# Convolution taps on TensorE between the attention scores, and two normalising statistics by Sqrt and reciprocal

## The chip, the cores and the metric

The kernel runs on one core of one Trainium2 chip. The metric is the time of one execution in device microseconds; of several runs the median is told. The core has five engines with a queue each: TensorE (PE; PEld is its weight load), VectorE (DVE), ScalarE (ACT), GpSimd (POOL) and SyncE (SP), which issues the loads. They wait for one another by semaphores: `wait_ge(s, n)` holds the engine's queue until `s` has reached `n`, and everything behind it on that engine waits too.

## The reference

Two layers over 256 positions of width 1024. Only the middle of the first layer is touched by the change:

```python
z = rms_norm(x) @ ab_w_in
q, k, v, u = split(z)
a = diff_attention(q, k, v)      # 4 heads, two score maps each, causal softmax
#   weights = probs[0] - lam * probs[1];  o = weights @ v
#   a = o * rsqrt(mean(o * o) + 1e-6) * subln_gain * (1 - lam_init)
c = conformer_conv(u)            # g = val * sigmoid(gate), 512 channels
#   y = causal depthwise convolution of g, 31 taps, + bias
#   8 groups of 64 channels: (y - mean) * rsqrt(var + 1e-6) * gain + bias, then silu
x = x + concat(a, c) @ ab_w_out
x = x + swiglu(rms_norm(x))
```

The second layer is a gated linear recurrence (HGRN2) and a top-2-of-8 mixture of experts, which takes two thirds of the time.

## The kernel before

Weights come in units of 1 MB: SyncE loads one into one of six `raw` slots, ScalarE writes its high half (`split_high`, L277), VectorE its low half (`split_low`, L282), and TensorE multiplies in three products (high by high, high by low, low by high; L1327 to L1329). Every engine runs its own list of instructions, in program order; the order of the work is written out by hand, and the semaphores alone tie the lists together.

In the first layer, after the input projection, the lists are these.

- **TensorE** makes the score products for six PSUM banks (L1439 to L1450: two banks of four products of 128 columns, four banks of two products of 256, each contracted over 64 rows, each followed by a masking product in bf16). Then `conv_part(0)` (L1461) makes 15 taps of one convolution channel group as products with diagonal matrices (L1457), accumulated in bank 0. Then it turns the softmax weights (L1464 to L1466), multiplies them by the values (L1472, L1474), takes the mean of the squares (L1486), makes the 15 taps of the other channel group (`conv_part(1)`, L1487), and after VectorE's `c_sum` the group means (L1490). Four output units follow (`ab_out_unit`, L1497 to L1500): units 0 and 1 take the attention's half, units 2 and 3 the convolution's. The group variances (L1495) stand in the middle of unit 0.
- **VectorE** finds the row maxima (`row_max`, L610) and mixes the weights (`weights`, L625), with its own taps between them (`conv_taps`, L576), the last eight steps (16 instructions) behind the second `weights`. Then come, in this order: the scaled attention output (L643), its low halves (L647), the sum of VectorE's and TensorE's taps (L651, `c_sum`), the split of a weight unit, the subtraction of the group means (L657), the product with the inverse deviation (L661), another split, and the low halves of the convolution's result (L665).
- **ScalarE** takes the exponentials (L1085) and scales them (L1092), then loads a function table by a dummy instruction (`table(ACT.Ln)`, L1101, executed at L994), copies the turned weights (L1104), squares the output (L1108), and calls `inv_rms` (L1030): Ln of the mean for both banks (L1036), then exp(-x/2) in place (L1039). The same helper makes the group norm's inverse deviations (L1119). Silu follows.

The inverse deviation thus reaches VectorE as `a_rs` and `g_rs`, set by ScalarE's Exp. `a_ln` and `g_ln` are set by its Ln.

Of the kernel before, what the change touches and what calls it, by code (L numbers as in the profile page):

```python
# [24 lines left out]
T = 256  # L25
# [48 lines left out]
def build(nc, A, out):  # L74
    with ExitStack() as ctx:
# [76 lines left out]
        def diag(n):  # L152

            return diag_a[:, n, :] if n < 16 else diag_b[:, n - 16, :]
# [315 lines left out]
        def _(dve):  # L470
# [168 lines left out]
            conv_taps(1, 8, TAPS - PE_TAPS)  # L639
            dve.wait_ge(sub_g, 1)  # L640
            for b in range(2):
                dve.wait_ge(a_rs, b + 1)
                dve.scalar_tensor_tensor(out=q_raw[:, b, :], in0=bank[:, 6 + b, :], scalar=par[:, C_SUB:C_SUB + 1], in1=rs[:, b, :],  # L643
                                         op0=ALU.mult, op1=ALU.mult).then_inc(a_of, 1)
# [9 lines left out]
            for b in range(2):  # L654
                dve.wait_ge(g_m, b + 1)
                v = conv_y[:, 2 * b:2 * b + 2, :]
                dve.tensor_tensor(v, v, bank[:, 2 + b, :].rearrange("p (a t) -> p a t", a=2), ALU.subtract).then_inc(g_c, 1)  # L657
            for b in range(2):
                dve.wait_ge(g_rs, b + 1)
                v = conv_y[:, 2 * b:2 * b + 2, :]  # L660
                dve.tensor_tensor(v, v, rs[:, b, :].rearrange("p (a t) -> p a t", a=2), ALU.mult).then_inc(g_n, 1)  # L661
# [319 lines left out]
        def _(act):  # L981
# [10 lines left out]
            def table(func):  # L992

                act.activation(warm[:, tables[0]:tables[0] + 1], eps[:], func)  # L994
                tables[0] += 1
# [43 lines left out]
                    act.activation(dst(i), dst(i), ACT.Exp, scale=-0.5).then_inc(rs_sem, 1)  # L1039


            norm_sums(0)
            split_high(act, 0)
            norm_high(0, C_MIX)
# [53 lines left out]
            numerators(4)  # L1098
            numerators(5)
            scaled(1, p_1)  # L1100
            table(ACT.Ln)  # L1101
            for h in range(HEADS):
                act.wait_ge(a_t, h + 1)
                act.activation(w_t[:, h, :], bank[:, 2 + h, 0:384], ACT.Copy).then_inc(a_wt, 1)  # L1104
# [1 line left out]
            for b in range(2):  # L1106
                act.wait_ge(a_o, b + 1)
                act.activation(sq[:, b, :], bank[:, 6 + b, :], ACT.Square).then_inc(a_sq, 1)  # L1108
            inv_rms(0, 2, lambda b: bank[:, 4 + b, :], lambda b: rs[:, b, :], a_ms, a_ln, a_rs, lambda b: (q_n, 4))
            for b in range(2):  # L1110
                act.wait_ge(a_of, b + 1)
                act.activation(h_h[:, 2 * b:2 * b + 2, :], q_raw[:, b, :].rearrange("p (a t) -> p a t", a=2), ACT.Copy).then_inc(a_h, 1)
            table(ACT.Ln)

            for b in range(2):
                act.wait_ge(g_c, b + 1)
                act.wait_ge(a_ms, b + 1)
                act.activation(sq[:, b, :].rearrange("p (a t) -> p a t", a=2), conv_y[:, 2 * b:2 * b + 2, :], ACT.Square).then_inc(g_sq, 1)
            inv_rms(0, 2, lambda b: bank[:, 2 + b, :], lambda b: rs[:, b, :], g_v, g_ln, g_rs, lambda b: (a_of, b + 1))  # L1119
            table(ACT.Silu)  # L1120
            for b in range(2):
                act.wait_ge(g_n, b + 1)
# [201 lines left out]
        def _(pe):  # L1324
# [98 lines left out]
            def qk_mean(i):  # L1423

                pe.wait_ge(qk_sq, i + 1)
                pe.matmul(bank[:, 4 + i, :], mean_64[:], sq[:, i % 2, :], start=True, stop=True).then_inc(qk_ms, 1)

            for u in range(N_AB_IN):
                if u in free:
                    pe.wait_ge(*free[u])  # L1430
                if u < 8:
                    unit_to_features(u, AB_BANK[u], norm=0 if u == 0 else None)
                else:
                    unit_to_tokens(u, AB_BANK[u], (lambda: qk_mean(3)) if u == 8 else None)
                if 5 <= u <= 7:
                    qk_mean(u - 5)
            pe.wait_ge(q_n, 4)
            pe.wait_ge(qk_ln, 4)
            for b in range(6):  # L1439
                qt = 0 if b < 2 else 1  # L1440
                c = b if b < 2 else (b - 2) // 2
                n, w = (4, P) if qt == 0 else (2, T)
                rows = slice(HD * c, HD * (c + 1))
                for g in range(n):
                    h = g if qt == 0 else 2 * ((b - 2) % 2) + g
                    pe.matmul(bank[:, 2 + b, g * w:(g + 1) * w], q_t[rows, h, qt * P:(qt + 1) * P], k_t[rows, h, 0:w],
                              start=True, stop=False, skip_group_check=True)
                    last = pe.matmul(bank[:, 2 + b, g * w + qt * P:g * w + (qt + 1) * P], ident_b[:], mask_b[:], start=False, stop=True,
                                     skip_group_check=True)
                last.then_inc(s_sc, 1)  # L1450
            pe.wait_ge(v_cp, 1)

            def conv_part(c):
                pe.wait_ge(c_diag, (c + 1) * PE_TAPS)
                for k in range(PE_TAPS):
                    first = TAPS - PE_TAPS + k
                    last = pe.matmul(bank[:, 0, c * T:(c + 1) * T], diag(c * PE_TAPS + k), conv_in[:, 2 + c, first:first + T],  # L1457
                                     start=k == 0, stop=k == PE_TAPS - 1, skip_group_check=True)
                return last

            conv_part(0)  # L1461
            for h in range(HEADS):
                pe.wait_ge(s_w, 4 + h + 1)
                pe.transpose(bank[:, 2 + h, 0:P], p_0[:, 0, h, :], ident[:])  # L1464
# [19 lines left out]
            for b in range(2):  # L1484
                pe.wait_ge(a_sq, b + 1)
                pe.matmul(bank[:, 4 + b, :], mean_all[:], sq[:, b, :], start=True, stop=True).then_inc(a_ms, 1)  # L1486
            conv_part(1).then_inc(c_pe, 1)  # L1487
            pe.wait_ge(c_sum, 1)
            for b in range(2):
                pe.matmul(bank[:, 2 + b, :], mean_64[:], conv_y[:, 2 * b:2 * b + 2, :], start=True, stop=True).then_inc(g_m, 1)  # L1490
# [297 lines left out]
```

## Time and profile before

| | before |
|---|---|
| median of 3 runs | 1529.62 us (1529.46 to 1531.52) |
| the profiled execution | 1534.49 us |
| its span, first to last instruction | 1532.4 us |
| TensorE matmul busy | 1493.6 us (97%) |
| TensorE weight load busy | 1275.8 us (83%) |
| VectorE busy | 1199.6 us (78%) |
| ScalarE busy | 994.0 us (65%) |
| mean granted TensorE clock | 0.991 |

A busy share is an average over stages with different limits; the stretch that the change touches lies between 82 and 141 us of the span. A timeline row gives the start in us from the start of the span, the length in us, the engine, the line, the operation, what it writes and reads, the size, and how many instructions were merged into the row; in brackets stands how long the engine was idle before it and what ended the wait. A granted clock of 1.00 is 2.4 GHz, 0.50 is 1.2 GHz.

### The profile page before, as it was taken

Reading aid. Unit: us, or ns where it says so; the run is one execution under the profiler, and the core shown is the slowest. Engines: PE = TensorE matmul, PEld = TensorE weight load, DVE = VectorE, ACT = ScalarE, POOL = GpSimd, SP = SyncE. Lnnn points to the kernel's source line nnn. Section 1 sums busy time; section 2 is a strip of 40 time slices with the busy share of each in tenths; the row PEclk is TensorE's granted clock in tenths of the full one; section 3 lists DMA queues with packets and bytes.
Section 4 is the critical chain, followed back from the end, with each engine's and each line's share of the span. In section 5 each row is a group of like instructions: output and inputs, shape, how many; then the busy total and the mean of one; then the engine's idle time right before and its main releaser. Section 6 shows DMA issues by size and latency. Waiting matters only on the chain.

```text
span 1532.4 us, 20418 instructions
## 1 busy us (share of the span) xinstructions
PE 1493.6 (97%) x8227; PEld 1275.8 (83%) x8227; DVE 1199.6 (78%) x1037; ACT 994.0 (65%) x856; POOL 109.0 (7%) x188
## 2 busy tenths in 40 slices
PE   6999999999999889999999999999999999999998
PEld 6977999989998678888888888888888888888886
DVE  5966544457375788898888889889989889888897
ACT  4557444356544667776777777777777677777774
POOL 7202500000134000000000000000000000000000
PEclk9979999999999999999999999999999999999999
DMA  9503555546520269999999999999999999999994
GB/s 309 170 24 110 192 192 183 181 157 193 178 99 2 96 230 389 348 370 346 357 375 364 347 363 361 367 349 371 357 346 373 353 350 369 349 355 374 358 367 162
DMA packets 205335, 426.75 MB, mean 278 GB/s; under 512 B 6737, under 2 KB 56074, under 8 KB 205242
## 3 DMA queue, kind: packets, MB, share of 16 engines
q1 hardware_dynamic: 204880, 424.78, 77.1%
q8 instruction: 61, 1.00, 0.3%
q0 software_dynamic: 320, 0.69, 0.2%
q14 instruction: 32, 0.26, 0.0%
q10 hardware_dynamic: 42, 0.01, 0.0%
HBM read 424.41 MB, written 1.05 MB: 278 GB/s over the span
## 4 chain that ended last, share of the span: by engine, by line
PE 68%; DVE 2%; ACT 1%; issue 0%; DVEq 0%; ACTq 0%
PE bank L1327 20%; PE bank L1329 20%; PE bank L1328 20%; PE bank L1581 2%; PE bank L1686 2%; PE bank L1657 2%; PE bank L1562 0%; PE bank L1563 0%; PE bank L1669 0%; PE bank L1670 0%; DVE w_l L282 0%; PE bank L1594 0%; ACT L994 0%; PE bank L1604 0%; DVE x L879 0%
## 5 line engine op out<-in xcount | busy, mean ns | idle before, releaser
L282 DVE TENSOR_TENSOR w_l<-raw,w_h 128x2048 fp32r<-128x2048 f32 x403 | 921.5, 2290 | 228.3 <-ACT w_h L277 227.1
L277 ACT ACTIVATE w_h<-raw 128x2048 fp32r<-128x2048 f32 x403 | 772.5, 1918 | 373.0 <-PE bank L1329 369.1
L1327 PE MATMUL bank<-w_h,hs_h 128*128 128x512 f32 x896 | 355.0, 396 | 2.2 <-DVE hs_l L889 1.4
L1329 PE MATMUL bank<-w_h,hs_l 128*128 128x512 f32 x896 | 349.6, 390 | 0.0
L1328 PE MATMUL bank<-w_l,hs_h 128*128 128x512 f32 x896 | 349.1, 390 | 0.0
L1327 PE MATMUL bank<-h_h,w_h 128*128 128x256 f32 x672 | 193.1, 287 | 7.4 <-DVE h_l L532 7.4
L1327 PEld LDWEIGHTS bank<-w_h,hs_h 128*128 128x128 f32 x896 | 168.3, 188 | 35.8 <-DVE hs_l L889 1.6
L1329 PEld LDWEIGHTS bank<-w_h,hs_l 128*128 128x128 f32 x896 | 168.2, 188 | 35.9
L1328 PEld LDWEIGHTS bank<-w_l,hs_h 128*128 128x128 f32 x896 | 168.5, 188 | 33.3
L1328 PE MATMUL bank<-h_l,w_h 128*128 128x256 f32 x672 | 191.3, 285 | 0.0
L1329 PE MATMUL bank<-h_h,w_l 128*128 128x256 f32 x672 | 191.2, 285 | 0.0
L1327 PE MATMUL bank<-w_h,ma_h 128*128 128x512 f32 x448 | 175.7, 392 | 0.0
L1329 PE MATMUL bank<-w_h,ma_l 128*128 128x512 f32 x448 | 174.4, 389 | 0.0
L1328 PE MATMUL bank<-w_l,ma_h 128*128 128x512 f32 x448 | 174.3, 389 | 0.0
L1327 PEld LDWEIGHTS bank<-h_h,w_h 128*128 128x128 f32 x672 | 130.1, 194 | 9.3 <-issue 8.7
L1328 PEld LDWEIGHTS bank<-h_l,w_h 128*128 128x128 f32 x672 | 130.1, 194 | 1.0 <-issue 0.7
L1329 PEld LDWEIGHTS bank<-h_h,w_l 128*128 128x128 f32 x672 | 130.1, 194 | 0.0
L1327 PEld LDWEIGHTS bank<-w_h,ma_h 128*128 128x128 f32 x448 | 84.1, 188 | 21.9 <-issue 4.9
L1329 PEld LDWEIGHTS bank<-w_h,ma_l 128*128 128x128 f32 x448 | 84.1, 188 | 17.7
L1328 PEld LDWEIGHTS bank<-w_l,ma_h 128*128 128x128 f32 x448 | 84.1, 188 | 17.0
L1327 PE MATMUL bank<-w_h,h_h 128*128 128x256 f32 (+1 forms) x160 | 53.9, 337 | 1.7 <-DVE h_l L795 1.7
L1329 PE MATMUL bank<-w_h,h_l 128*128 128x256 f32 (+1 forms) x160 | 52.1, 325 | 0.0
(273 smaller groups left out, 1395.7 us busy)
## 6 DMA issues: line engine op xcount, KB each, us to landing
raw<-in_moe_w_in SPq DMA_DIRECT2D x224, 1024.0 KB, 6.0
raw<-in_moe_w_out SPq DMA_DIRECT2D x112, 1024.0 KB, 5.7
raw<-in_ffn_w_in SPq DMA_DIRECT2D x22, 1024.0 KB, 5.0
raw<-in_hgrn_w_in SPq DMA_DIRECT2D x16, 1024.0 KB, 5.2
raw<-in_ffn_w_out SPq DMA_DIRECT2D x11, 1024.0 KB, 4.8
raw<-in_ab_w_in SPq DMA_DIRECT2D x10, 1024.0 KB, 10.9
raw<-in_ab_w_out SPq DMA_DIRECT2D x4, 1024.0 KB, 4.8
raw<-in_hgrn_w_out SPq DMA_DIRECT2D x4, 1024.0 KB, 5.0
```

Source lines behind the costliest of these rows:

```text
L277: act.activation(w_h[:, u0 % S, :], raw[:, u0 % R, :], ACT.Copy).then_inc(w_high, 1)
L282: eng.tensor_tensor(w_l[:, u0 % S, :], raw[:, u0 % R, :], w_h[:, u0 % S, :], ALU.subtract).then_inc(w_low, 1)
L1327: pe.matmul(o, a_high, b_high, start=start, stop=False, skip_group_check=True)
L1328: pe.matmul(o, a_high, b_low, start=False, stop=False, skip_group_check=True)
L1329: return pe.matmul(o, a_low, b_high, start=False, stop=stop, skip_group_check=True)
L1581: last = pe.matmul(bank[:, b, v], dk[:, g % 2, v], dq[:, g % 2, v], start=True, stop=True)
L1657: last = pe.matmul(bank[:, 5 + i, c * P:(c + 1) * P], x_b[:, part, tt, f], sel[:, b, tt, :], start=tt == 0 and part == 0, stop=tt == 1 and ...
L1686: last = pe.transpose(bank[:, 2, c * P:(c + 1) * P], m_act[:, c * P:(c + 1) * P], ident[:])
```

## The change

Three things are edited.

- On TensorE, the taps move. `conv_part` takes a range of taps. After each score product of the second bank one tap of channel group 0 is issued, after each of the four wide banks' products another one (12 taps in all), then the last three taps of group 0 and the first seven of group 1, all ahead of the turning of the weights. Of group 1 only eight taps stay where all 15 stood.
- On ScalarE, both calls of `inv_rms` in the first layer's middle become `roots`: Sqrt of the mean plus epsilon into `rs`, which sets `a_ln` or `g_ln`. The Exp is gone, the first dummy loads the table of Sqrt, and the second `table(ACT.Ln)` is gone.
- On VectorE, two `reciprocal` of `rs` in place (128x512 each, one for each bank) are put ahead of the scaled output, and two ahead of the product with the inverse deviation. They wait for `a_ln` and `g_ln` and set `a_rs` and `g_rs`.

```diff
@@ -639,6 +639,9 @@
             conv_taps(1, 8, TAPS - PE_TAPS)
             dve.wait_ge(sub_g, 1)
             for b in range(2):
+                dve.wait_ge(a_ln, b + 1)
+                dve.reciprocal(rs[:, b, :], rs[:, b, :]).then_inc(a_rs, 1)
+            for b in range(2):
                 dve.wait_ge(a_rs, b + 1)
                 dve.scalar_tensor_tensor(out=q_raw[:, b, :], in0=bank[:, 6 + b, :], scalar=par[:, C_SUB:C_SUB + 1], in1=rs[:, b, :],
                                          op0=ALU.mult, op1=ALU.mult).then_inc(a_of, 1)
@@ -655,6 +658,9 @@
                 dve.wait_ge(g_m, b + 1)
                 v = conv_y[:, 2 * b:2 * b + 2, :]
                 dve.tensor_tensor(v, v, bank[:, 2 + b, :].rearrange("p (a t) -> p a t", a=2), ALU.subtract).then_inc(g_c, 1)
+            for b in range(2):
+                dve.wait_ge(g_ln, b + 1)
+                dve.reciprocal(rs[:, b, :], rs[:, b, :]).then_inc(g_rs, 1)
             for b in range(2):
                 dve.wait_ge(g_rs, b + 1)
                 v = conv_y[:, 2 * b:2 * b + 2, :]
@@ -1039,6 +1045,13 @@
                     act.activation(dst(i), dst(i), ACT.Exp, scale=-0.5).then_inc(rs_sem, 1)
 
 
+            def roots(src, ready, done, free):
+
+                for b in range(2):
+                    act.wait_ge(ready, b + 1)
+                    act.wait_ge(*free(b))
+                    act.activation(rs[:, b, :], src(b), ACT.Sqrt, bias=eps[:]).then_inc(done, 1)
+
             norm_sums(0)
             split_high(act, 0)
             norm_high(0, C_MIX)
@@ -1098,7 +1111,7 @@
             numerators(4)
             numerators(5)
             scaled(1, p_1)
-            table(ACT.Ln)
+            table(ACT.Sqrt)
             for h in range(HEADS):
                 act.wait_ge(a_t, h + 1)
                 act.activation(w_t[:, h, :], bank[:, 2 + h, 0:384], ACT.Copy).then_inc(a_wt, 1)
@@ -1106,17 +1119,16 @@
             for b in range(2):
                 act.wait_ge(a_o, b + 1)
                 act.activation(sq[:, b, :], bank[:, 6 + b, :], ACT.Square).then_inc(a_sq, 1)
-            inv_rms(0, 2, lambda b: bank[:, 4 + b, :], lambda b: rs[:, b, :], a_ms, a_ln, a_rs, lambda b: (q_n, 4))
+            roots(lambda b: bank[:, 4 + b, :], a_ms, a_ln, lambda b: (q_n, 4))
             for b in range(2):
                 act.wait_ge(a_of, b + 1)
                 act.activation(h_h[:, 2 * b:2 * b + 2, :], q_raw[:, b, :].rearrange("p (a t) -> p a t", a=2), ACT.Copy).then_inc(a_h, 1)
-            table(ACT.Ln)
 
             for b in range(2):
                 act.wait_ge(g_c, b + 1)
                 act.wait_ge(a_ms, b + 1)
                 act.activation(sq[:, b, :].rearrange("p (a t) -> p a t", a=2), conv_y[:, 2 * b:2 * b + 2, :], ACT.Square).then_inc(g_sq, 1)
-            inv_rms(0, 2, lambda b: bank[:, 2 + b, :], lambda b: rs[:, b, :], g_v, g_ln, g_rs, lambda b: (a_of, b + 1))
+            roots(lambda b: bank[:, 2 + b, :], g_v, g_ln, lambda b: (a_of, b + 1))
             table(ACT.Silu)
             for b in range(2):
                 act.wait_ge(g_n, b + 1)
@@ -1434,6 +1446,16 @@
                     unit_to_tokens(u, AB_BANK[u], (lambda: qk_mean(3)) if u == 8 else None)
                 if 5 <= u <= 7:
                     qk_mean(u - 5)
+            def conv_part(c, k0, k1):
+                if k0 == 0:
+                    pe.wait_ge(c_diag, (c + 1) * PE_TAPS)
+                    pe.wait_ge(v_cp, 1)
+                for k in range(k0, k1):
+                    first = TAPS - PE_TAPS + k
+                    last = pe.matmul(bank[:, 0, c * T:(c + 1) * T], diag(c * PE_TAPS + k), conv_in[:, 2 + c, first:first + T],
+                                     start=k == 0, stop=k == PE_TAPS - 1, skip_group_check=True)
+                return last
+
             pe.wait_ge(q_n, 4)
             pe.wait_ge(qk_ln, 4)
             for b in range(6):
@@ -1447,18 +1469,14 @@
                               start=True, stop=False, skip_group_check=True)
                     last = pe.matmul(bank[:, 2 + b, g * w + qt * P:g * w + (qt + 1) * P], ident_b[:], mask_b[:], start=False, stop=True,
                                      skip_group_check=True)
-                last.then_inc(s_sc, 1)
-            pe.wait_ge(v_cp, 1)
-
-            def conv_part(c):
-                pe.wait_ge(c_diag, (c + 1) * PE_TAPS)
-                for k in range(PE_TAPS):
-                    first = TAPS - PE_TAPS + k
-                    last = pe.matmul(bank[:, 0, c * T:(c + 1) * T], diag(c * PE_TAPS + k), conv_in[:, 2 + c, first:first + T],
-                                     start=k == 0, stop=k == PE_TAPS - 1, skip_group_check=True)
-                return last
-
-            conv_part(0)
+                    if g == n - 1:
+                        last.then_inc(s_sc, 1)
+                    if b == 1:
+                        conv_part(0, g, g + 1)
+                    elif b > 1:
+                        conv_part(0, 2 * b + g, 2 * b + g + 1)
+            conv_part(0, 12, PE_TAPS)
+            conv_part(1, 0, 7)
             for h in range(HEADS):
                 pe.wait_ge(s_w, 4 + h + 1)
                 pe.transpose(bank[:, 2 + h, 0:P], p_0[:, 0, h, :], ident[:])
@@ -1484,7 +1502,7 @@
             for b in range(2):
                 pe.wait_ge(a_sq, b + 1)
                 pe.matmul(bank[:, 4 + b, :], mean_all[:], sq[:, b, :], start=True, stop=True).then_inc(a_ms, 1)
-            conv_part(1).then_inc(c_pe, 1)
+            conv_part(1, 7, PE_TAPS).then_inc(c_pe, 1)
             pe.wait_ge(c_sum, 1)
             for b in range(2):
                 pe.matmul(bank[:, 2 + b, :], mean_64[:], conv_y[:, 2 * b:2 * b + 2, :], start=True, stop=True).then_inc(g_m, 1)
```

## Rows read from the trace of the kernel before

**Rows 1.** The page: the span, and the chain that ended last by engine.

```profile
span 1532.4 us, 20418 instructions
...
PE 68%; DVE 2%; ACT 1%; issue 0%; DVEq 0%; ACTq 0%
```

**Rows 2.** Timeline of TensorE: start, us, engine, line, operation, tiles, size, count.

```profile
82.57 0.48 PE L1446 MATMUL bank<-k_t,q_t 64*128 64x128 f32 x2
...
83.14 0.49 PE L1446 MATMUL bank<-k_t,q_t 64*128 64x128 f32 x2
...
97.43 1.22 PE L1446 MATMUL bank<-k_t,q_t 64*128 64x256 f32 x2
...
98.66 8.94 PE L1457 MATMUL bank<-conv_in,xn 128*128 128x256 f32 x30
...
113.61 6.21 PE L1457 MATMUL bank<-conv_in,diag_b 128*128 128x256 f32 x28
...
120.60 1.98 PE L1490 MATMUL bank<-conv_y,mean 128*128 128x512 f32 x4 [0.79 <-DVE conv_y L651]
...
125.17 1.88 PE L1495 MATMUL bank<-sq,mean 128*128 128x512 f32 x4
...
135.10 0.39 PE L1327 MATMUL bank<-w_h,h_h 128*128 128x512 f32 x1
```

**Rows 3.** Busy time by engine, then granted TensorE clock, in three stretches.

```profile
86.20:103.10 16.90, 16.90 (x41) 9.32 (x42) 11.78 (x33) 9.41 (x39) 0.00 (x0) 0.50 0.00 0
437.60:440.50 2.90, 0.12 (x2) 0.00 (x0) 2.81 (x7) 0.29 (x1) 1.91 (x4) 1.00 0.64 170
441.20:444.40 3.20, 3.20 (x18) 3.20 (x16) 1.30 (x3) 0.60 (x1) 1.04 (x2) 0.50 0.22 84
```

**Rows 4.** Timeline of VectorE from the scores to the group norm.

```profile
87.96 0.69 DVE L610 TENSOR_REDUCE smx<-bank 128x4 f32<-128x512 f32 x1 [1.62 <-PE bank L1448]
...
98.91 0.69 DVE L610 TENSOR_REDUCE smx<-bank 128x2 f32<-128x512 f32 x1 [1.04 <-PE bank L1448]
...
104.16 6.89 DVE L576 SCALAR_TENSOR_TENSOR conv_y<-conv_in,dw,conv_y 128x256 f32<-128x256 f32 x16
...
116.12 1.41 DVE L643 SCALAR_TENSOR_TENSOR q_raw<-bank,par,rs 128x512 f32<-128x512 f32 x2 [5.06 <-ACT rs L1039]
...
117.56 1.35 DVE L647 TENSOR_TENSOR h_l<-q_raw,h_h 128x512 fp32r<-128x512 f32 x2
...
119.86 0.69 DVE L651 TENSOR_TENSOR conv_y<-bank,conv_y 128x512 f32<-128x512 f32 x1 [0.94 <-PE bank L1457]
...
129.75 1.29 DVE L661 TENSOR_TENSOR conv_y<-conv_y,rs 128x512 f32<-128x512 f32 x2 [5.81 <-ACT rs L1039]
130.96 2.29 DVE L282 TENSOR_TENSOR w_l<-raw,w_h 128x2048 fp32r<-128x2048 f32 x1
```

**Rows 5.** Timeline of ScalarE over the same stretch.

```profile
103.67 1.28 ACT L994 ACT_TABLE_LOAD   x1
...
107.96 1.64 ACT L1104 ACTIVATE w_t<-bank 128x384 f32<-128x384 f32 x4 [2.79 <-PE bank L1466]
...
113.38 0.69 ACT L1036 ACTIVATE rs<-bank,eps 128x512 f32<-128x512 f32 x1 [0.27 <-PE bank L1486]
114.08 1.28 ACT L1039 ACT_TABLE_LOAD   x1
...
126.23 0.69 ACT L1036 ACTIVATE rs<-bank,eps 128x512 f32<-128x512 f32 x1 [1.62 <-PE bank L1495]
```

**Rows 6.** Reciprocals by line: count, shortest, median, longest ns, starts, size.

```profile
L489 DVE RECIPROCAL n_stat<-n_stat x8: 147/164/165, 8.1 to 526.5; 128x1 f32<-128x1 f32 x8
...
L618 DVE RECIPROCAL rsum<-ssum x2: 195/196/196, 94.4 to 101.7; 128x8 f32<-128x8 f32 x2
...
L713 DVE RECIPROCAL lb<-lb x1: 203/203/203, 351.7 to 351.7; 128x8 f32<-128x8 f32 x1
...
L863 DVE RECIPROCAL pick<-pick x1: 165/165/165, 549.0 to 549.0; 128x2 f32<-128x2 f32 x1
```

## The prediction

> **What bounds the kernel now.** I read the page first: the chain that ended last lies on TensorE for 68%, on VectorE and ScalarE together for 3% [rows 1]. What moves TensorE's work in the first layer therefore moves the end by the same amount, provided nothing else in the layer takes over. Next the timelines of the three engines between the attention scores and the last output unit [rows 2, 4, 5], and the granted clock [rows 3]. The reader is to see four things. (1) TensorE's clock stands at 0.50 (1.2 GHz, against 2.4 at 1.00) from 86.2 to 103.1 us, through nearly all of the score products and the first half of the taps that follow them [rows 3]. (2) VectorE waits for those scores only twice, 1.62 and 1.04 us, and then has 6.89 us of its own taps, up to 111.05 [rows 4]. (3) The seven microseconds in which ScalarE and VectorE make the head norm are covered on TensorE by the second channel group's 15 taps: its row of 28 records ends at 119.82, and TensorE then stands still only 0.79 us [rows 2]. (4) The group norm's chain (waits of 5.81 and 1.62 us on VectorE and ScalarE, [rows 4, 5]) runs beside output units 0 and 1 and costs TensorE nothing; unit 2, which needs its result, starts at 135.10 [rows 2].
>
> **Part 1, the taps between the scores.** One tap is two records of 6.21/28 = 0.222, so 0.444 us at 1.00 [rows 2]. A narrow score with its mask takes 83.14 - 82.57 = 0.57 at 1.00; the last wide one took 98.66 - 97.43 = 1.23 at 0.50, so about 0.62 at 1.00 [rows 2]. The trace does not show the mixture at full clock; between full overlap of the two and none I take none. If the clock holds: four scores alone to 84.87; four with a tap each, 4 x 1.02, to 88.95; eight wide with a tap each, 8 x 1.06, to 97.45; ten more taps, 4.44, to 101.9. Before, 15 taps ended near 107.5 (98.66 + 8.94, [rows 2]). So TensorE is 5.6 us earlier there and has seven taps fewer, 7 x 0.444 = 3.1 us, to do later.
>
> Little of it reaches VectorE. Its second row maximum now waits until about 88.5 instead of 87.96 (a tap stands behind each score), the sixth no longer waits its 1.04 us [rows 4]: +0.55 - 1.04 = -0.5. Its 6.89 us of taps end at 110.55 instead of 111.05. ScalarE's scaled weights end 0.5 earlier too, and the table load behind them (1.28 at 103.67, [rows 5], and 0.2 for its dummy) ends near 104.65; the copies of the transposed weights start there, not at 107.96 where they had waited 2.79 for TensorE [rows 5]. That is 3.3 us, and it carries through the value products, the squares and the means: the second statistic (before at 113.38 for 0.69, [rows 5]) is done at 110.75. The remaining eight taps (3.55 us) end at 113.4 instead of 119.82.
>
> **Part 2, Sqrt and reciprocal.** Removed on ScalarE: a table load of 1.28 us between Ln and Exp (114.08, [rows 5]), its like in the group norm, the two Exps behind each, and one further load. Sqrt in place of Ln I cost at the same 0.69. The Trainium skill says in "ScalarE: Activation LUTs", section "Table sets: the hidden batching unit", that Ln and Exp share a set, so that no load would lie between them and nothing would be saved there; the row of 1.28 us says that here it does lie there, and the row decides.
>
> Added: two reciprocals of 128x512 on VectorE, twice, and ahead of everything that follows there. No such size is in the trace; the small ones are: 164 ns for 1 element a row, 165 for 2, 195 for 8 (overlapping the instruction before it) and 203 for 8 (not overlapping), [rows 6]. A bound from below is the 128x512 addition, 0.69 us [rows 4]. Slopes: (195 - 164)/7 = 4.4 ns an element, so 2.4 us for 512; (203 - 165)/6 = 6.3, so **3.4 us**; (203 - 147)/7 = 8.0, so 4.25 us. I take 3.4: it compares the two rows that are alike in all but size.
>
> The Trainium skill says in "VectorE: DVE Perf Modes", section "First, the fixed hardware budget", that reciprocal runs iterated divide steps with a repeat count of 8. Read as eight cycles an element at that page's 0.96 GHz this is an estimate of 4.3 us, near the upper slope; the sum by it is that of the dear price, below.
>
> Now the order on VectorE. Behind the reciprocals are queued the scaled output (1.41), its low halves (1.35), the sum of the two tap halves (0.69) and a weight split [rows 4], and TensorE waits for all of these before its next mean and output unit 0. Starting at 110.55: 2 x 3.4 gives 117.35, where the old chain started the scaled output at 116.12; the sum of the taps starts 1.44 + 1.35 later, at 120.15, against 119.86. The whole front gain is gone, and **+0.3** stands in its place. The cover is gone as well: TensorE is idle from 113.4 to 120.85, 7.4 us where it was 0.79.
>
> **What the idleness costs.** In this trace TensorE stood still from 437.6 to 440.5 (0.12 busy of 2.90), and its clock was at 0.50 from 441.2 to 444.4, with TensorE busy throughout [rows 3]. After the scores the clock was still 0.50 at 103.1, though dense taps had run since 98.66 [rows 2, 3]. So about 4.2 us of work at half speed follow such a gap: 2.1 us lost. The variances (before at 125.17, [rows 2]) come 0.3 + 2.1 later.
>
> **The group norm.** The first Sqrt starts at 126.23 + 2.4 = 128.6 and ends at 129.3 [rows 5]. Two reciprocals: 136.1. Two products, 1.29; a weight split, 2.29, [rows 4]; the low half at the price of the 0.69 rows: 140.3. TensorE is at unit 2 at 135.10 + 0.3 + 2.1 = 137.5 and waits 2.8 us. Before, this wait did not exist. Sum at unit 2: 140.3 - 135.1 = **+5.2 us**. With another price r the sum is 5.2 + 4 (r - 3.4), since four reciprocals are in line. The Silu table load now hides under the reciprocals; I cost it at nothing, and were the reciprocals cheap it would be 1.28 again. From unit 2 on TensorE runs as before, and the later layers start that much later; their loads wait for the same chain.
>
> The profiled execution took 1534.49 us (span 1532.4, [rows 1]), the median of the three runs is 1529.62. The difference is added to the median: 1529.6 + 5.2 = 1534.8.
>
> **Rivals.**
> *Reciprocals at the price of an addition (0.69).* Then they end at 111.45, the tap sum starts at 114.25, TensorE is idle under a microsecond, the clock stays, unit 2 is not waited for: -5.6 us, 1524.0. This is the other side; it decides from about r = 2.1, where the sum is zero. Against it: 8 elements already cost 30 to 38 ns more than 1 or 2 [rows 6].
> *Cheap end of the slopes, 2.4.* Tap sum at 118.15, unit 2 at 136.3: +1.2, 1530.8.
> *Dear end, 4.25.* +8.6, and the wait for unit 2 grows beyond four microseconds, so a second fall of the clock (2.1): +10.7, 1540.3.
> *The second fall at 3.4.* 2.8 us of wait is near the 2.9 us that brought one [rows 3]: up to +7.3, 1536.9. I count this in the forecast's own range.
> *The clock falls in the scores anyway.* The four first scores stand alone for 2.3 us before the first tap; in the kernel before, 3.6 us of scores sufficed [rows 2, 3]. The 11.25 us of TensorE work from 86.2 to 97.45 would double, the sixth scores come at 108 instead of 97, VectorE ends its taps near 120.4: about +15, 1544.6. Against it: the taps use all 128 rows and start within that stretch.
>
> **How the numbers follow.** Forecast (r from 2.9 to 3.9, with or without the second fall) 0.62; cheap slope 0.12; dear end 0.10; price of an addition 0.08; clock falls in the scores 0.05; nothing to be seen for a reason that I missed 0.03. A measurement of this kernel tells 0.2%, 3.1 us, from no change. Slower: 0.62 less the 0.05 of it below 3.1 us, with 0.10 and 0.05: 0.72. Same: 0.12 + 0.03 + 0.05 = 0.20. Faster: 0.08. The range leaves out the price of an addition and the fall in the scores: from the cheap end, 1530.8, less 1.3 us for what I took from rows that overlap, 1529.5, to the dear end, 1541.0.
>
> **What the profile would show.** Two reciprocal rows of 128x512 near 3.4 us each, before the scaled output and again in the group norm; granted clock 1.00 from the first score through the tenth extra tap; VectorE's last taps ending near 110.5; TensorE idle some 7 us before the first group mean, 0.50 behind it for about 4 us; a wait of 2 to 3 us at unit 2. The forecast is wrong if the reciprocals are under 2.5 us, if the clock is 0.50 amid the scores, or if VectorE reaches the reciprocals much before 110.

## The result and the profile of the changed kernel

The changed kernel takes **1547.45 us** (median of 9 runs, 1536.44 to 1552.11); the kernel before, run beside it, 1530.58 (9 runs, 1529.46 to 1532.45). The ratio is 1.0091, interval 1.0074 to 1.0107. The nine times fall into groups: 1536.44, 1536.95 and 1536.97 with a mean granted clock of 0.993, five from 1546.88 to 1547.86 with 0.984 to 0.986, and the profiled one, 1552.11 (span 1550.7) with 0.982. The forecast was 1534.8, the range ended at 1541.0: the three low runs lie in it, the six others and the median do not.

All profile rows below are of the changed kernel's 1552.11 us execution until another kernel is named; rows of before are those shown ahead of the prediction. First the page, span and chain (answering [rows 1]): TensorE still sets the end, with almost the same share, over a span that is 18.3 us longer.

```profile
span 1550.7 us, 20415 instructions
...
PE 67%; DVE 1%; ACT 1%; issue 0%; DVEq 0%; ACTq 0%
```

Next the granted clock by stretch (answering [rows 3]). The columns are the stretch, its length, then busy us (records) of TensorE, its weight loads, VectorE, ScalarE and GpSimd, then the granted clock, the DMA share and GB/s.

```profile
82.00:85.00 3.00, 3.00 (x17) 1.92 (x16) 0.75 (x3) 2.19 (x3) 0.00 (x0) 1.00 0.00 0
86.00:112.00 26.00, 26.00 (x60) 13.14 (x59) 11.55 (x31) 8.45 (x36) 0.00 (x0) 0.50 0.00 1
113.00:129.00 16.00, 11.42 (x59) 8.99 (x57) 15.44 (x23) 6.60 (x12) 0.00 (x0) 1.00 0.00 1
130.00:136.00 6.00, 5.32 (x9) 2.87 (x10) 4.16 (x5) 1.26 (x2) 0.00 (x0) 0.50 0.31 97
150.00:153.00 3.00, 2.57 (x6) 2.09 (x7) 1.81 (x4) 3.00 (x4) 0.00 (x0) 0.53 0.58 205
```

TensorE is at 1.00 (2.4 GHz) when the scores begin, and at 0.50 (1.2 GHz) all the while from 86 to 112, busy for every microsecond of it. Finer stretches put the edges at 85.3 and 112.6: 27.3 us, where the kernel before had 17.1 (86.1 to 103.2, the stretch in [rows 3]). Two shorter stretches at half clock are new, one after each place where TensorE now stands still. The timeline of TensorE (answering [rows 2]):

```profile
81.59 0.49 PE L1468 MATMUL bank<-k_t,q_t 64*128 64x128 f32 x2
...
83.90 0.48 PE L1468 MATMUL bank<-k_t,q_t 64*128 64x128 f32 x2
...
84.38 0.65 PE L1455 MATMUL bank<-conv_in,xn 128*128 128x256 f32 x2
...
92.71 1.22 PE L1468 MATMUL bank<-k_t,q_t 64*128 64x256 f32 x2
...
95.04 1.22 PE L1468 MATMUL bank<-k_t,q_t 64*128 64x256 f32 x2
...
107.93 4.58 PE L1455 MATMUL bank<-conv_in,xn 128*128 128x256 f32 x10
...
130.68 3.78 PE L1508 MATMUL bank<-conv_y,mean 128*128 128x512 f32 x4 [6.25 <-DVE conv_y L654]
...
150.43 0.79 PE L1339 MATMUL bank<-w_h,h_h 128*128 128x512 f32 x1 [2.26 <-DVE h_l L671]
```

From one wide score to the next, with a tap between, it is 95.04 - 92.71 = 2.33 us, and the same from each to the next. The clock rises only behind a stretch of taps alone: it starts at 107.93 and it is 1.00 from 112.6 (before, taps alone from 98.66 and 1.00 from 103.2). TensorE then waits 6.25 us ahead of the group mean and 2.26 ahead of unit 2. VectorE (answering [rows 4]) and then ScalarE (answering [rows 5]):

```profile
89.52 0.69 DVE L610 TENSOR_REDUCE smx<-bank 128x4 f32<-128x512 f32 x1 [4.16 <-PE bank L1470]
...
108.17 0.69 DVE L610 TENSOR_REDUCE smx<-bank 128x2 f32<-128x512 f32 x1 [3.76 <-PE bank L1470]
...
113.43 6.89 DVE L576 SCALAR_TENSOR_TENSOR conv_y<-conv_in,dw,conv_y 128x256 f32<-128x256 f32 x16
120.84 6.57 DVE L643 RECIPROCAL rs<-rs 128x512 f32<-128x512 f32 x2 [0.52 <-ACT rs L1053]
127.32 1.31 DVE L646 SCALAR_TENSOR_TENSOR q_raw<-bank,par,rs 128x512 f32<-128x512 f32 x2
...
129.94 0.68 DVE L654 TENSOR_TENSOR conv_y<-bank,conv_y 128x512 f32<-128x512 f32 x1
...
139.86 6.57 DVE L663 RECIPROCAL rs<-rs 128x512 f32<-128x512 f32 x2 [4.68 <-ACT rs L1053]
```

```profile
112.94 1.28 ACT L1000 ACT_TABLE_LOAD   x1
...
121.01 0.69 ACT L1053 ACTIVATE rs<-bank,eps 128x512 f32<-128x512 f32 x1 [0.27 <-PE bank L1504]
...
140.71 1.28 ACT L1000 ACT_TABLE_LOAD   x1
```

Read along the path, after against before: the second row maximum 89.52 against 87.96 (+1.6), the sixth 108.17 against 98.91 (+9.3), the sixteen last taps 113.43 against 104.16 (+9.3), the scaled output 127.32 against 116.12 (+11.2: the reciprocals take 6.57 us, and the shorter chain on ScalarE gives most of it back), the tap sum 129.94 against 119.86 (+10.1), unit 2 150.43 against 135.10 (+15.3: half clock behind the gap, and the second pair of reciprocals). The scores themselves begin at 81.59 here and at 82.57 in the kernel before [rows 2], so that counted from the first score each of these is 1.0 us larger. **The largest step, 7.7 us, lies between the second row maximum and the sixth**, where the change was meant to gain; no reciprocal of 128x512 has run by then.

### The profile page after: what moved, and what is told of

It reads as the page before. It is cut to its first block, busy times and chain, and to the rows that moved or that the text cites. A ratio compares the mean times of both kernels' runs of the same rounds, so it can differ in the third digit from the quotient of the medians.

```text
span 1550.7 us, 20415 instructions
## 1 busy us (share of the span) xinstructions
PE 1504.0 (97%) x8227; PEld 1278.7 (82%) x8227; DVE 1212.6 (78%) x1041; ACT 987.6 (64%) x848; POOL 109.2 (7%) x188
## 4 chain that ended last, share of the span: by engine, by line
PE 67%; DVE 1%; ACT 1%; issue 0%; DVEq 0%; ACTq 0%
PE bank L1339 20%; PE bank L1341 20%; PE bank L1340 20%; PE bank L1599 2%; PE bank L1704 2%; PE bank L1675 2%; PE bank L1581 0%; PE bank L1580 0%; PE bank L1688 0%; PE bank L1687 0%; DVE w_l L282 0%; PE bank L1612 0%; ACT L1000 0%; PE bank L1622 0%; DVE x L885 0%
## 5 line engine op out<-in xcount | busy, mean ns | idle before, releaser
L1340 PE MATMUL bank<-w_l,h_h 128*128 128x256 f32 (+1 forms) x160 | 53.1, 332 | 0.0
```

Of the source, the lines that this page charges most:

```text
L1340: pe.matmul(o, a_high, b_low, start=False, stop=False, skip_group_check=True)
```

## Experiments

Three theories stand for the excess over the forecast. CLOCK: the clock falls among the scores and stays at 0.50 as long as scores and taps alternate; this makes the upper group of times. MIXING: the alternation is dear by itself. RECIPROCALS: the four divisions and what waits for them make the time. Each experiment is compared with runs of the kernel before on its own chip (medians 1531.41 for e1 to e4, 1531.77 for e5 to e8, 1531.35 for e9 and e10).

| kernel | median us (runs) | lowest, highest | ratio to before, interval |
|---|---|---|---|
| e1 taps moved, Ln and Exp | 1532.81 (12) | 1526.68, 1539.46 | 1.0008, 0.9986 to 1.0030 |
| e2 Sqrt and reciprocal, taps where they were | 1536.92 (5) | 1536.76, 1539.57 | 1.0041, 1.0028 to 1.0054 |
| e3 change, a tap after every score | 1538.75 (4) | 1538.03, 1540.58 | 1.0051, 1.0036 to 1.0066 |
| e4 as e3, Ln and Exp | 1530.63 (11) | 1528.65, 1531.64 | 0.9993, 0.9984 to 1.0002 |
| e5 four taps spread, Ln and Exp | 1529.24 (11) | 1526.65, 1530.21 | 0.9982, 0.9973 to 0.9991 |
| e6 as e5, Sqrt and reciprocal | 1539.35 (4) | 1536.67, 1539.67 | 1.0046, 1.0031 to 1.0062 |
| e7 as e6, gap filled | 1535.61 (8) | 1534.63, 1537.64 | 1.0028, 1.0017 to 1.0038 |
| e8 as e5, tap sum first | 1525.08 (5) | 1524.00, 1525.34 | 0.9958, 0.9945 to 0.9972 |
| e9 before, a filler per score | 1528.43 (11) | 1526.40, 1531.08 | 0.9985, 0.9976 to 0.9994 |
| e10 as e5, group norm alone by Sqrt | 1530.54 (11) | 1530.00, 1534.60 | 1.0004, 0.9995 to 1.0013 |

### e1: the taps alone

Against the changed kernel, both norms go back to Ln and Exp:

```diff
-                dve.reciprocal(rs[:, b, :], rs[:, b, :]).then_inc(a_rs, 1)
...
-            roots(lambda b: bank[:, 4 + b, :], a_ms, a_ln, lambda b: (q_n, 4))
+            inv_rms(0, 2, lambda b: bank[:, 4 + b, :], lambda b: rs[:, b, :], a_ms, a_ln, a_rs, lambda b: (q_n, 4))
```

> The taps are moved as in the change, Ln and Exp are kept as before (no reciprocals of 128x512). Three theories. CLOCK: the changed kernel loses its 17 us in two terms, some 10 from a TensorE clock that falls amid the scores and holds at 0.50 through scores and taps mixed, and some 6 from the reciprocals; without the reciprocals this run then falls apart into two groups: where the clock falls about 1537 us (the sixth row maximum comes near 108 us of the span and VectorE's taps end near 120, as in the changed kernel's profile, then Exp is ready about when they end), where it holds about 1526 us. MIXING: scores of 64 rows and taps of 128 rows are slow in turn, whatever the clock; then about 1537 in every execution. RECIPROCALS: these make nearly all of the 17 us and the taps nothing; then 1527 to 1531 in every execution.

Twelve runs of one program gave six times from 1526.68 to 1527.33 (mean clock 0.995 to 0.996) and six from 1538.29 to 1539.46 (0.986 to 0.988), nothing between. Only one of them, of the upper six, was profiled (1539.22). Its granted clock by stretch:

```profile
83.00:109.50 26.50, 26.50 (x62) 13.17 (x61) 11.12 (x30) 8.25 (x36) 0.00 (x0) 0.50 0.00 1
110.00:117.00 7.00, 7.00 (x43) 6.34 (x43) 6.61 (x17) 5.41 (x11) 0.00 (x0) 1.00 0.00 0
```

The same half-clock stretch without one large reciprocal, and a step of 11.8 us between the groups (1538.9 - 1527.1, their middles): RECIPROCALS is out as the cause of the upper group. That the clock held through the scores in the lower six is read from their mean: 26.5 us at half clock are 26.5 x 0.5 / 1537 = 0.009 of it, and the two groups lie 0.008 apart. There the moved taps gain 4.3 us (1527.1 against 1531.41), so MIXING, which slows every execution, is out too.

### e2: the roots and reciprocals alone

The other half of the change on the kernel before: `roots` and the four reciprocals, with the taps behind the scores.

```diff
+                dve.reciprocal(rs[:, b, :], rs[:, b, :]).then_inc(a_rs, 1)
...
+                dve.reciprocal(rs[:, b, :], rs[:, b, :]).then_inc(g_rs, 1)
```

> Sqrt and reciprocal as in the change, the taps stand where they stood before. Two reciprocals of 3.28 us each stand twice on the path. CLOCK: the tap sum starts near 122.5 us of the span instead of 119.86, TensorE waits 3.4 us for it, its clock may fall there (2 us), and it waits 2.5 to 3 us at output unit 2; 1536 to 1538 us. MIXING: the same, 1536 to 1538 us. RECIPROCALS: 1543 us or more.

The median is 1536.92, 5.5 us over before, as expected, and no second group ten microseconds up (two of the five runs lie 2.6 us above the other three). Timelines of VectorE and of TensorE in this kernel:

```profile
110.46 6.56 DVE L643 RECIPROCAL rs<-rs 128x512 f32<-128x512 f32 x2 [2.01 <-ACT rs L1053]
...
128.33 6.57 DVE L663 RECIPROCAL rs<-rs 128x512 f32<-128x512 f32 x2 [3.96 <-ACT rs L1053]
```

```profile
120.29 3.35 PE L1502 MATMUL bank<-conv_y,mean 128*128 128x512 f32 x4 [3.23 <-DVE conv_y L654]
...
138.90 0.50 PE L1339 MATMUL bank<-w_h,h_h 128*128 128x512 f32 x1 [2.25 <-DVE h_l L671]
```

The second channel group's taps still cover part of the reciprocals: TensorE waits 3.23 us, not the 6.25 of the whole change. The wait at unit 2 is 2.25. The two halves do not add: e1's lower group gains 4.3, e2 loses 5.5, and the lower group of the whole change loses 6.4 (1536.95 against 1530.58), five more than their sum. The waits ahead of the group mean point to the reason: with the clock held in the scores the whole change waits 6.98 us there (e3 and e6, below), 3.75 more than e2, and the seven taps that moved forward are 3.1 of these. They were the cover of the reciprocals.

### e3 and e4: a tap from the first score on

If TensorE's clock falls because of the stretch of scores alone, a tap behind every score should hold it. e3 does it to the whole change, e4 to the moved taps alone.

```diff
-                    if b == 1:
-                        conv_part(0, g, g + 1)
-                    elif b > 1:
-                        conv_part(0, 2 * b + g, 2 * b + g + 1)
-            conv_part(0, 12, PE_TAPS)
-            conv_part(1, 0, 7)
+                    tap = 4 * b + g if b < 2 else 4 + 2 * b + g
+                    if tap < PE_TAPS:
+                        conv_part(0, tap, tap + 1)
+                    else:
+                        conv_part(1, 0, 1)
+            conv_part(1, 1, 7)
```

> The change, but a tap follows every score product from the first on, the first bank's too (16 taps of the 22 among the scores, six behind them). CLOCK: no stretch of scores alone is left, the granted clock is 1.00 from 82 us through the scores to the end of the taps near 102 us, the scattered times of the changed kernel (1536 to 1552) draw together at 1535 to 1537.5 us. MIXING: the pairs of score and tap still take 1.9 to 2.3 us each, 1547 us. RECIPROCALS: 1547 us, as the change.

> As the run with taps from the first score on, and Ln and Exp kept as before: no reciprocals of 128x512. CLOCK: clock 1.00 through the scores, VectorE's taps end near 110.5 us, TensorE's last eight taps near 113.4, the tap sum starts near 115.6 instead of 119.86; 1525.5 to 1527.5 us, faster than the kernel before. MIXING: about 1537 us. RECIPROCALS: 1530 us.

The clock did hold and neither kernel has a second group, but the time was missed: 1538.75 and 1530.63, each over its bracket. Clock by stretch, VectorE and TensorE of e3:

```profile
80.00:116.00 36.00, 30.82 (x139) 19.04 (x138) 26.71 (x56) 17.72 (x53) 0.00 (x0) 1.00 0.00 1
117.00:123.50 6.50, 3.68 (x5) 1.62 (x6) 5.58 (x7) 1.89 (x3) 0.00 (x0) 0.50 0.06 7
```

```profile
87.72 0.69 DVE L610 TENSOR_REDUCE smx<-bank 128x4 f32<-128x512 f32 x1 [3.36 <-PE bank L1470]
```

```profile
79.58 0.48 PE L1468 MATMUL bank<-k_t,q_t 64*128 64x128 f32 x2
...
80.64 0.49 PE L1468 MATMUL bank<-k_t,q_t 64*128 64x128 f32 x2
...
93.20 0.70 PE L1468 MATMUL bank<-k_t,q_t 64*128 64x256 f32 x2
...
94.48 0.70 PE L1468 MATMUL bank<-k_t,q_t 64*128 64x256 f32 x2
```

Two things were wrong in the expectation. The second row maximum now comes 8.14 us after the first score (87.72 - 79.58), where it was 5.39 in the kernel before (87.96 - 82.57, [rows 2, 4]): seven taps stand ahead of its last score, and VectorE's chain starts that much later. And a narrow score with its tap takes 80.64 - 79.58 = 1.06 us at full clock, but a wide one 94.48 - 93.20 = 1.28, not the 1.06 of the prediction.

### e5 and e6: the four first taps spread

A tap behind the second and the fourth score of each of the first two banks: a shorter run of scores alone, and only three taps ahead of the second row maximum. The rival, SCATTER, says that the two groups of times have another origin and stay.

```diff
-                    if b == 1:
-                        conv_part(0, g, g + 1)
+                    if b < 2 and g % 2 == 1:
+                        conv_part(0, 2 * b + g // 2, 2 * b + g // 2 + 1)
```

> Ln and Exp as before. The same taps in the same number among the scores as in the change, but the first four stand behind the second and fourth product of each of the first two banks instead of all behind the second bank's: no stretch of four scores alone is left, and the second bank's scores end no later. CLOCK: with the taps alone half of the executions ended at 1527 us and half at 1538.5; here all end at 1526.5 to 1527.6 us, clock 1.00 through the scores. A rival, SCATTER (the two groups come from something else that differs from execution to execution, such as the loads ahead of the scores): two groups again, 1527 and 1538 us.

> The change with its first four taps spread in the same way, Sqrt and reciprocals kept. CLOCK: all at the changed kernel's lower group, 1536 to 1537.3 us, none at 1547. SCATTER: both groups again. The distance to the run with Ln and Exp is what the four reciprocals cost with a full clock in the scores: 9 to 10 us.

e5 has eleven runs from 1526.65 to 1530.21, and none near 1538 where e1 had six of twelve; e6 has four, none near 1547. SCATTER falls. (e5 and e6 ran on another chip than e1; e3 and e4, which ran on e1's chip, have no upper group either.) Only four of e5's eleven are within the 1526.5 to 1527.6 us expected; the other seven are at 1528.83 and above. Clock by stretch, then VectorE's last taps, ScalarE's second statistic of the head norm and TensorE's group mean of e5, then clock and TensorE of e6:

```profile
80.00:112.00 32.00, 29.42 (x135) 19.22 (x134) 23.22 (x58) 21.10 (x58) 0.00 (x0) 1.00 0.00 1
112.50:119.00 6.50, 6.09 (x10) 3.50 (x11) 3.89 (x4) 1.79 (x4) 0.00 (x0) 0.50 0.42 138
```

```profile
100.47 6.89 DVE L576 SCALAR_TENSOR_TENSOR conv_y<-conv_in,dw,conv_y 128x256 f32<-128x256 f32 x16
...
106.71 0.69 ACT L1036 ACTIVATE rs<-bank,eps 128x512 f32<-128x512 f32 x1 [0.27 <-PE bank L1499]
...
112.91 3.78 PE L1503 MATMUL bank<-conv_y,mean 128*128 128x512 f32 x4 [2.78 <-DVE conv_y L651]
```

```profile
114.00:124.00 10.00, 5.86 (x10) 3.31 (x11) 7.59 (x9) 2.52 (x4) 0.00 (x0) 0.50 0.26 83
138.00:141.00 3.00, 3.00 (x7) 2.42 (x8) 1.88 (x3) 3.00 (x3) 0.00 (x0) 0.50 0.81 288
```

```profile
118.14 3.78 PE L1508 MATMUL bank<-conv_y,mean 128*128 128x512 f32 x4 [6.98 <-DVE conv_y L654]
...
125.60 1.88 PE L1513 MATMUL bank<-sq,mean 128*128 128x512 f32 x4
...
137.94 0.80 PE L1339 MATMUL bank<-w_h,h_h 128*128 128x512 f32 x1 [2.25 <-DVE h_l L671]
```

With the clock held in the scores, Sqrt and reciprocal cost 1539.35 - 1529.24 = 10.1 us, about what was expected of the difference; the level of e6 was expected two microseconds lower, and only one of its four runs (1536.67) is there. In both, TensorE's clock falls again at the gap ahead of the group mean.

### e7: the gap filled

Is the half clock behind the gap a cost, or hidden (HIDDEN) since VectorE sets the pace there? Twenty-eight dummy products that nothing reads fill the gap of e6; no value of the result comes from them.

```diff
             conv_part(1, 7, PE_TAPS).then_inc(c_pe, 1)
+            keep_warm(28, 1)
             pe.wait_ge(c_sum, 1)
```

> As the run with spread taps and reciprocals, and 28 dummy products of 512 columns in bf16 into a free bank on TensorE where it otherwise waits some 7 us for the tap sum. They change no value. FALL IN THE GAP: the clock that falls in this gap and returns 4 us behind its end costs 2 us, so 1534 to 1535.3 us, clock 1.00 behind the gap. Rival, HIDDEN: TensorE waits for the group norm's reciprocals at output unit 2 anyhow, so a slow clock before it costs nothing: the same 1536 to 1537.3 us, with a longer wait at unit 2.

The median is 1535.61, 3.7 us less than e6, so HIDDEN falls, though the eight runs and the four overlap by a microsecond; 2 us had been expected. Clock by stretch, and TensorE:

```profile
80.00:141.00 61.00, 57.09 (x251) 38.07 (x250) 49.26 (x74) 30.54 (x71) 0.00 (x0) 1.00 0.11 37
```

```profile
110.82 6.21 PE L1346 MATMUL bank<-ident_h 128*128 128x512 bf16 x28
117.96 1.98 PE L1509 MATMUL bank<-conv_y,mean 128*128 128x512 f32 x4 [0.94 <-DVE conv_y L654]
...
122.53 1.88 PE L1514 MATMUL bank<-sq,mean 128*128 128x512 f32 x4
...
134.87 0.50 PE L1339 MATMUL bank<-w_h,h_h 128*128 128x512 f32 x1 [2.25 <-DVE h_l L671]
```

The group mean starts when it did in e6 (117.96 against 118.14) but takes 1.98 us, not 3.78. From it to the variances it is 4.57 us, not 7.46, so the fall at this gap costs 2.9 us; unit 2 starts 3.1 us earlier (134.87 against 137.94) after the same wait. The clock stays at 1.00 behind that wait too, where e6 had it at 0.50.

### e8: the tap sum ahead of the scaled output

e5 still loses 2.78 us at the group mean, since VectorE makes the scaled output and its low halves ahead of the tap sum. In e8 the tap sum goes first, and the weight split that followed it goes behind the two subtractions of the group mean.

```diff
             conv_taps(1, 8, TAPS - PE_TAPS)
+            dve.wait_ge(c_pe, 1)
+            dve.wait_ge(c_y, 4 * TAPS - 2 * PE_TAPS)
+            dve.tensor_tensor(conv_y[:, 2:4, :], bank[:, 0, :].rearrange("p (a t) -> p a t", a=2), conv_y[:, 2:4, :],
+                              ALU.add).then_inc(c_sum, 1)
             dve.wait_ge(sub_g, 1)
```

> Ln and Exp, spread taps, and on VectorE the sum of the taps is put ahead of the scaled attention output, the weight split behind the subtraction of the group means. The sum then starts when TensorE's last tap is done (near 10 us ahead of where it did, by the span 112.7 less the start of the scores), not behind the head norm; TensorE's wait of 2.8 us shrinks under 1 us and its clock stays at 1.00. If the order on VectorE is what holds TensorE there, 1523.5 to 1525.5 us, 2 to 3.5 below the run without the reorder; if the attention's low halves hold output unit 0 anyhow, the same 1527 us.

The median is **1525.08 us, 6.7 below the kernel before and some 22 below the change's median**: the version that beats both. VectorE's tap sum and TensorE's group mean, then the clock:

```profile
110.27 0.69 DVE L642 TENSOR_TENSOR conv_y<-bank,conv_y 128x512 f32<-128x512 f32 x1 [2.80 <-PE bank L1450]
111.02 1.98 PE L1503 MATMUL bank<-conv_y,mean 128*128 128x512 f32 x4 [0.78 <-DVE conv_y L642]
```

```profile
80.00:141.00 61.00, 58.16 (x257) 40.49 (x258) 42.40 (x82) 42.16 (x90) 7.38 (x12) 1.00 0.21 70
```

The wait is 0.78 us in place of 2.78, and no stretch is at 0.50. With the reciprocals this order was not tried: in e8 VectorE waits 2.80 us for TensorE's last tap ahead of the sum, and in e6 the reciprocals run at that place.

### e9: the clock alone, no tap moved

If the gain of the moved taps is the full clock (CLOCK ALONE) rather than their place (PLACE), the kernel before should gain it from a dummy product behind each score. Sixteen of them, into a bank that is written afresh later; no value comes from them.

```diff
-                last.then_inc(s_sc, 1)
-            pe.wait_ge(v_cp, 1)
+                    if g == n - 1:
+                        last.then_inc(s_sc, 1)
+                    if b == 0 and g == 0:
+                        pe.wait_ge(v_cp, 1)
+                    keep_warm(1, 0)
```

> The kernel before, its taps where they stood, Ln and Exp; behind each of the 16 score products one dummy product of 512 columns in bf16 into bank 0, which the taps overwrite later. CLOCK ALONE: what the moved taps bring is the full clock in the scores; then this filler, which moves no tap, brings most of it: the clock at 1.00 from the scores on, TensorE's taps end near 104 us of the span instead of 107.5, the tap sum near 117 instead of 119.86, 1527 to 1528.5 us against 1531.5. PLACE: what they bring is the seven taps made earlier; then the filler only adds its 16 x 0.22 us, 1532 to 1535 us.

The median is 1528.43, 2.9 us below before, so PLACE falls. Clock by stretch and TensorE:

```profile
79.00:141.00 62.00, 59.72 (x265) 41.89 (x264) 41.00 (x78) 42.17 (x88) 5.10 (x8) 1.00 0.21 68
```

```profile
93.42 6.64 PE L1460 MATMUL bank<-conv_in,xn 128*128 128x256 f32 x30
```

The taps run behind the scores as before, in 6.64 us instead of 8.94 [rows 2]. e5, with the taps moved, is 2.5 us below its before, e9 2.9 below its own: the clock in the scores alone brings as much, and no tap has to move for it. Whether the place of the taps adds something in e8's order, where VectorE waits for TensorE's last tap, is not shown; the filler with the tap sum first was not tried.

### e10: which pair of reciprocals costs

e5 with Sqrt and reciprocal in the group norm alone:

```diff
             for b in range(2):
+                dve.wait_ge(g_ln, b + 1)
+                dve.reciprocal(rs[:, b, :], rs[:, b, :]).then_inc(g_rs, 1)
...
-            table(ACT.Ln)
+            table(ACT.Sqrt)
...
-            inv_rms(0, 2, lambda b: bank[:, 2 + b, :], lambda b: rs[:, b, :], g_v, g_ln, g_rs, lambda b: (a_of, b + 1))
+            roots(lambda b: bank[:, 2 + b, :], g_v, g_ln, lambda b: (a_of, b + 1))
```

> As the run with spread taps, Ln and Exp, but the group norm's statistic by Sqrt and reciprocal; the head norm keeps Ln and Exp. The reciprocals' 10 us (1539.3 less 1529.2 us) come apart: by the rows of the kernel before the group norm's two end 10.8 us behind the first Sqrt, 2.6 us after TensorE has reached output unit 2, so 1530.5 to 1533 us and a wait of 2 to 3 us at unit 2; the remaining 7 us belong to the head norm's two, by the gap before the tap sum. If instead the group norm's are the larger part, 1535 us or more.

The median is 1530.54, 0.8 us below its before, where e5 is 2.5 below its own: by that the group norm's pair costs 1.7 us, and the head norm's the other 8.4 of e6's 10.1 if the two add, which no run with the head norm's pair alone shows. TensorE at the group mean and at unit 2:

```profile
113.21 1.98 PE L1506 MATMUL bank<-conv_y,mean 128*128 128x512 f32 x4 [2.77 <-DVE conv_y L651]
...
130.12 0.50 PE L1337 MATMUL bank<-w_h,h_h 128*128 128x512 f32 x1 [2.25 <-DVE h_l L668]
```

The wait at unit 2 is the 2.25 of e6 and e2. Behind the same wait at the group mean the clock is 1.00 here (1.98 us for the mean) and was 0.50 in the profiled run of e5 (3.78), and the runs of e10 reach up to 1534.60; so this split is an estimate, good to some two microseconds.

## Why the prediction was wrong

**The step that failed is the first of Part 1, "if the clock holds", and its price was the rival "the clock falls in the scores anyway" with a chance of 0.05, which the range left out.** What the runs showed in its place: the clock stood at 0.50 for 27.3 us of scores and taps, and that costs 10.5 us (1547.45 against 1536.95). That rival's working came out nearly line by line: sixth scores foretold at 108, measured 108.1 (the last one starts at 106.69, the tap behind its mask at 107.93); VectorE's taps foretold to end near 120.4, measured 113.43 + 6.89 = 120.32; +15 foretold, +16.9 measured on the medians. Counted from the first score, which came 1.0 us earlier than in the kernel before, these two places lie about a microsecond later than foretold; that the readings meet so closely is in part luck. By the mean clock it was the mechanism of six runs in nine. The chance was set by the sentence that the taps "use all 128 rows and start within that stretch", which rests on no row. What the rows did say spoke against it: at half clock, taps alone had run from 98.66 to 103.1 before the clock rose [rows 2, 3], and the change starts with four scores that have no tap. Nothing in the trace showed that taps between scores hold or raise the clock; the honest chance was nearer to even, and the range had to reach past 1544.6.

**The rest of Part 1, at held clock.** Three points of it can be checked on e3 and e5. A narrow score with a tap: 1.02 foretold, 1.06 measured. A wide one: 1.06 foretold, 1.28 measured (e3); half of the 1.23 at 0.50 is not what a wide score takes at 1.00 beside a tap, and eight of these make 1.7 us. That little of the gain reaches VectorE is right: counted from the first score (78.82 in e5, 82.57 before), its last taps end at 28.5 us in both (foretold 0.5 earlier), and the second statistic of the head norm starts 2.9 us earlier (27.89 against 30.81; foretold 3.3).

**Part 2.** The reciprocal was taken at 3.4 us; 6.57 for two, **3.28** each, measured. The comparison of two rows alike in all but size [rows 6] was the right one; the rivals of 0.69, 2.4 and 4.25 fall with it. By the repeat count of 8 in the Trainium skill, "VectorE: DVE Perf Modes", section "First, the fixed hardware budget", the estimate was 4.3 us. The trace disagrees, and its 3.28 us for 512 elements a row decides. The table loads went as foretold: one load of 1.28 stands ahead of the copies, none between the two Sqrts, and the one at 140.71 lies under the second pair of reciprocals, as the working said.

**The cover that is gone.** Foretold: TensorE idle 7.4 us, then half clock for some 4.2 us of work, 2.1 lost. Measured: 6.25 us idle (6.98 in e3 and e6, where the clock holds in the scores), half clock from 129.7 to 136.5, which is 5.8 us of work behind the gap. That this costs time was shown by e7 against e6: 2.9 us at this gap where 2.1 was foretold, and 3.7 us for the falls here and at unit 2 together, against 2.1 + 2.1 in the prediction.

**The group norm.** A wait of 2.8 us at unit 2 foretold, 2.26 measured, and the second fall of the clock, counted as possible, is there (0.53 in the stretch from 150). So the forecast without the fall in the scores came near: the three runs in which, by their mean clock, it stayed took 1536.44 to 1536.97, against the 1536.9 worked out for 3.4 us with the second fall. That it meets to 0.1 us is in part luck: terms were off both ways (the wide scores with their taps 1.7 us dearer, the first fall 0.8 dearer, four reciprocals 0.5 cheaper), and e6, with the clock held in the scores as well, took 1539.35. What was mis-weighed was whether the full clock would be had at all. Two sums of the rivals are off by under a microsecond and change nothing: 11.25 us doubled from 86.2 on end at 108.7, not 108, and two reciprocals of 0.69 from 110.55 on end at 111.93, not 111.45.

**What stays open.** One program fell into the half clock in six runs of nine here and in six of twelve in e1, and held it in the others; no run shows what decides it in a given execution. The 4.6 us between the profiled run and the five near 1547.5 are not explained either: only the slowest was profiled. Some of it may lie ahead of the stretch, since its scores begin at 81.59 and those of the ten experiments' profiles between 78.82 and 79.85. That the full clock in e3 to e10 comes from what stands between the first scores is shown; what it is in a tap or a dummy product that holds the clock is not.

## What to carry to other kernels

Before work is interleaved to fill TensorE, read the granted clock row by row: if a stretch is at half clock while TensorE is busy, the first question is whether the new mixture is at full clock, and it deserves a case of its own with a large chance, since here it outweighed everything else (10.5 us of the 16.9 us loss lie between the change's two groups of times). A gain by moving filler forward is paid where that filler covered a chain; look up what the moved instructions hid and count that wait with the clock that follows it. And the order on the engine that is waited for was worth 4.2 us (the tap sum first, e8 against e5), more than the moved taps had brought in e5 (2.5).

## What the runs showed of the hardware that was not expected

- TensorE's clock fell to 0.50 at 85.3 us with no idle time in its records since the 64-row scores had begun at 81.59, and stayed there for 27.3 us, busy throughout: through scores and taps in turn and the first 4.7 us of taps alone. It stayed at 1.00 through the scores when the first tap came after the second score (e5) or a 512-column dummy after each (e9).
- By the mean granted clock the same program on the same chip was at full clock through the scores in some executions and at half clock in others: two groups of six, 11.8 us apart (e1, 0.996 and 0.988).
- A gap of 2.25 us ahead of unit 2 was followed by half clock in e6 and by 1.00 in e7 and e10; one of 2.78 us ahead of the group mean was followed by half clock in e5, and one of 2.77 by 1.00 in e10. The length of the gap alone did not decide it.
- A reciprocal of 128x512 took 3.28 us, 4.8 times the 0.69 us of an addition of that size.
